# Reordering the seven products at the entry to the second feed-forward, with the last right operand made in quarters

## The diff under test

In unit U of the second feed-forward the products are made in the order 0, 1, 3, 2, 5, 4, and product 0 of unit U+1 goes ahead of product 6. The matmuls that sum the squares stand between the two and no longer use bank 4 for the sample tokens and 6, 7 for the rest, but 2 and 4, 5. Product (U+1, 1) now waits until ScalarE has taken the logarithm, since it writes bank 4. `t4_sum`, `t4_hi` and `t4_lo` work in quarters (four instructions each). Copies, sums and operand splits are put in the order in which the products ask for them; the operands that products need are the same.

```diff
+    ENTRY_AT = (0, 1, 3, 2, 5, 4, 7)
...
         def r_banks(norm):
-            return 0 if norm == 0 else 6
+            return {0: 0, 1: 6, 2: 4, 3: 6}[norm]
...
+            def t4_hi(m):
+
+                act.wait_ge(t4_raw, 2 * KP + 1 + m + 1)
+                act.activation(x_op_hi(1, 6)[:, m, :], x_op_raw(1, 6)[:, m, :], ACT.Copy).then_inc(xop_hi, 1)
...
-                w_op_hi(u + 1, 0)
+                if f == 0:
+                    w_op_hi(u + 1, 0)
                 w_op_hi(u + 1, 1)
                 if f > 0:
                     norm_log(2)
...
+                if m == KP - 1:
+                    first_sum(UNITS, 0, sr[:, 0, :])
+                    x_part_hi(1, 5, 0)
+                    x_part_hi(1, 5, 1)
                 t2_hi(1, m)
-            first_sum(UNITS, 0, sr[:, 0, :])
+            x_part_hi(1, 5, 2)
+            x_part_hi(1, 5, 3)
+            first_sum(UNITS, 3, sr[:, 2, :])
             for m in range(KP):
                 t3_late_hi(m)
-            for m in range(KP):
-                x_part_hi(1, 5, m)
             first_sum(UNITS, 2, sr[:, 1, :])
-            first_sum(UNITS, 3, sr[:, 2, :])
             act.wait_ge(sq_added, (KT - 1) * 2)
             w_op_hi(UNITS, 6)
-            t4_hi(1)
+            w_op_hi(UNITS + 1, 0)
+            for m in range(KP):
+                t4_hi(m)
             first_gate_end(1)
...
                 second_sum(u, v, 4, sr[:, 2, :])
-                t4_lo(f)
-                w_op_lo(u + 1, 0)
+                second_sum(u, v, 5, sr[:, 1, :])
+                t4_sum(0)
+                t4_sum(1)
+                for m in range(KP):
+                    t4_lo(m)
+                    if m < KP - 2:
+                        t4_sum(m + 2)
                 w_op_lo(u + 1, 1)
                 w_op_lo(u + 1, 3)
-                second_sum(u, v, 5, sr[:, 1, :])
                 w_op_lo(u + 1, 4)
                 dve.wait_ge(r_set, 2 * f + 1)
...
             second_sum(UNITS, UP_UNITS, 1, sr[:, 0, :])
+            add_square(2, KT - 1)
+            w_op_lo(UNITS, 6)
+            w_op_lo(UNITS + 1, 0)
             t4_pieces(1, 0, KP)
-            t4_sum(1)
-            w_op_lo(UNITS, 6)
             first_gate_end(1)
...
+            def entry_units():
+
+                u, v = UNITS, UP_UNITS
+                pe.wait_ge(free[SET_A], released[SET_A][g_wo[-2][1]])
+                product(u, 0, ready=True)
+                pe.wait_ge(free[SET_B], released[SET_B][g_wo[-1][1]])
+                product(u, 1, ready=True)
+                product(u, 3, ready=True)
+                pe.wait_ge(act_rd, nth(3, v, 1))
+                product(u, 2, ready=True)
+                pe.wait_ge(act_rd, nth(3, v, 2))
+                product(u, 5, ready=True)
+                pe.wait_ge(act_rd, nth(3, v, 3))
+                product(u, 4, ready=True)
+                product(u + 1, 0)
+                pe.wait_ge(dve_rd, drained(u, 3))
+                norm_means(2)
+                product(u, 6, ready=True)
+                pe.wait_ge(log_set, 2)
+                product(u + 1, 1)
+                up_unit_end(u + 1, v + 1)
```

More of the change, by code:

```diff
@@ L144, in made @@
             idx = {3: 4, 4: 3}.get(idx, idx)
+        if u == UNITS and isinstance(i, int):
+            idx = ENTRY_AT[idx]
+        if u == UNITS + 1 and idx == 0 and isinstance(i, int):
+            idx = -1
         return NPROD * (u - 1) + FIRST_PRODUCTS + idx + 1 + 2 * NPROD * i
@@ L172, in hybrid_trunk @@
     order = [(idx, m) for m in range(KP - 1) for idx in (0, 1, 2)]
-    order += [(0, KP - 1)] + [(3, m) for m in range(KP)] + [(1, KP - 1), (2, KP - 1)]
-    order += [(4, m) for m in range(KP)] + [(5, m) for m in range(KP)]
+    order += [(0, KP - 1)] + [(3, m) for m in range(KP)] + [(1, KP - 1), (5, 0), (5, 1), (2, KP - 1)]
+    order += [(5, m) for m in range(2, KP)] + [(4, m) for m in range(KP)] + [(6, m) for m in range(KP)]
     for n, key in enumerate(order):
         X_OP_AT[1][key] = X_OPS_1 + n + 1
-    for m in range(KP):
-        X_OP_AT[1][6, m] = X_OPS_1 + len(order) + 1
     def t3_at(f, m, late=False):
@@ L1121, in p_hi_round, with t4_hi_whole @@
                 act.activation(hp_hi[:, :, 4 * P * g:4 * P * g + w], p_ps(g)[:, :, 0:w], ACT.Copy).then_inc(p_hi, 1)
[L1123 to L1126 removed]
+            def t4_hi_whole():
+                act.wait_ge(t4_raw, KP + 1)
+                act.activation(x_op_hi(0, 6)[:], x_op_raw(0, 6)[:], ACT.Copy).then_inc(xop_hi, 1)
+            def t4_hi(m):
+                act.wait_ge(t4_raw, 2 * KP + 1 + m + 1)
+                act.activation(x_op_hi(1, 6)[:, m, :], x_op_raw(1, 6)[:, m, :], ACT.Copy).then_inc(xop_hi, 1)
             def first_sum(u, idx, dst, i=0):
@@ L1330, in _ @@
             w_op_hi(1, 6)
-            t4_hi(0)
+            t4_hi_whole()
             first_sum(1, 3, hq[:, 5, :])
@@ L1745, in t4_pieces, with t4_sum_whole, t4_lo_whole, t4_sum @@
                                              ).then_inc(t4_raw, 1)
[L1747 to L1751, removed]
+            def t4_sum_whole():
+                dve.wait_ge(t4_raw, KP)
+                dve.wait_ge(xop_lo, X_OP_AT[0][2, KP - 1])
+                dve.tensor_tensor(x_op_raw(0, 6)[:], x_op_raw(0, 6)[:], x_op_lo(0, 2)[:].bitcast(F32),
                                   ALU.subtract).then_inc(t4_raw, 1)
-            def t4_lo(f):
-                dve.wait_ge(xop_hi, X_OP_AT[f][6, 0])
-                dve.tensor_tensor(x_op_lo(f, 6)[:], x_op_raw(f, 6)[:], x_op_hi(f, 6)[:].bitcast(F32),
+            def t4_lo_whole():
+                dve.wait_ge(xop_hi, X_OP_AT[0][6, 0])
+                dve.tensor_tensor(x_op_lo(0, 6)[:], x_op_raw(0, 6)[:], x_op_hi(0, 6)[:].bitcast(F32),
                                   ALU.subtract).then_inc(xop_lo, 1)
+            def t4_sum(m):
+                dve.wait_ge(t4_raw, KP + 1 + m + 1)
+                dve.wait_ge(xop_lo, X_OP_AT[1][2, m])
+                dve.tensor_tensor(x_op_raw(1, 6)[:, m, :], x_op_raw(1, 6)[:, m, :],
+                                  x_op_lo(1, 2)[:, m, :].bitcast(F32), ALU.subtract).then_inc(t4_raw, 1)
+            def t4_lo(m):
+                dve.wait_ge(xop_hi, X_OP_AT[1][6, m])
+                dve.tensor_tensor(x_op_lo(1, 6)[:, m, :], x_op_raw(1, 6)[:, m, :],
+                                  x_op_hi(1, 6)[:, m, :].bitcast(F32), ALU.subtract).then_inc(xop_lo, 1)
             def r_of(q):
@@ L1766, in second_sum @@
                 dve.wait_ge(prod, made(u, idx, i))
-                dve.wait_ge(act_rd, nth(3, v, {1: 1, 5: 2, 4: 3}[idx], i))
+                copied = {1: 1, 4: 2, 5: 3} if u == UNITS else {1: 1, 5: 2, 4: 3}
+                dve.wait_ge(act_rd, nth(3, v, copied[idx], i))
                 dve.tensor_tensor(two(first), product_of(u, idx), two(first), ALU.add).then_inc(dve_rd, 1)
@@ L2111, in _ @@
             second_sum(1, 1, 1, hq[:, 0, :])
-            t4_sum(0)
+            t4_sum_whole()
             w_op_lo(1, 5)
@@ L2119, in _ @@
                 first_scaled(q)
-            t4_lo(0)
+            t4_lo_whole()
             second_sum(1, 1, 4, hq[:, 5, :])
@@ L2419, in _ @@
                 if m == KP - 1:
-                    t3_late_sum(m)
+                    x_part_lo(1, 5, 0)
+                    x_part_lo(1, 5, 1)
                 t2_lo(1, m)
-                add_square(2, j)
+                if m < KP - 1:
+                    add_square(2, j)
+            x_part_lo(1, 5, 2)
+            x_part_lo(1, 5, 3)
+            t3_late_sum(KP - 1)
             for m in range(KP):
                 t3_late_lo(m)
-            for m in range(KP):
-                x_part_lo(1, 5, m)
             second_sum(UNITS, UP_UNITS, 1, sr[:, 0, :])
+            add_square(2, KT - 1)
+            w_op_lo(UNITS, 6)
+            w_op_lo(UNITS + 1, 0)
             t4_pieces(1, 0, KP)
-            t4_sum(1)
-            w_op_lo(UNITS, 6)
             first_gate_end(1)
@@ L2607, in up_unit @@
                 v = up_before(u)
[L2608 to L2621, removed]
@@ L2622, in up_unit, with up_unit_end @@
-                product(u, 1, i, first)
+                pe.wait_ge(dve_rd, drained(u - 2, 4, i))
+                product(u, 0, i)
+                pe.wait_ge(dve_rd, drained(u - 1, 1, i))
+                product(u, 1, i)
+                up_unit_end(u, v, i)
+            def up_unit_end(u, v, i=0):
                 pe.wait_ge(act_rd, nth(3, v, 1, i))
[L2624 to L2627, removed]
+                product(u, 2, i)
+                pe.wait_ge(dve_rd, drained(u - 1, 3, i))
+                product(u, 3, i)
@@ L2628, in up_unit @@
                 pe.wait_ge(act_rd, nth(3, v, 2, i))
[L2629 to L2632, removed]
+                product(u, 4, i)
                 pe.wait_ge(act_rd, nth(3, v, 3, i))
-                product(u, 5, i, first)
+                product(u, 5, i)
                 pe.wait_ge(dve_rd, drained(u, 2, i))
-                product(u, 6, i, first)
+                product(u, 6, i)
@@ L2712, in ffn @@
                 else:
```

(3 more changed lines are left out.)

3 lines of the change are left out of this document (1 added, 2 removed).

## The computation

```
x = x + concat(y_a, y_b, y_c) @ w_o
h = rms_norm(x, norm_ffn2)
x = x + 0.5 * ((silu(h @ w_ffn2_gate) * (h @ w_ffn2_up)) @ w_ffn2_down)
```

## Baseline

| | |
|---|---|
| three timed runs, median (lowest, highest) | 1968.64 us (1964.01, 1970.42) |
| profiled execution, span from the first to the last instruction | 1962.7 us |
| TensorE matmuls busy | 1926.2 us, 98% of the span |
| VectorE / ScalarE / GpSimd busy | 66% / 38% / 5% |
| mean granted TensorE clock | 0.998 of full speed |

### Profiler output for the unedited kernel

The page is one execution under the profiler, slowest core; times in us unless marked ns, Lnnn a source line. Parts: engine busy times, 40 slices in busy tenths (PEclk is TensorE's granted clock), DMA queues, the critical chain, the costliest instruction groups (busy, mean ns, idle before and its releaser), DMA issues.

```text
span 1962.7 us, 36263 instructions
## 1 busy us (share of the span) xinstructions
PE 1926.2 (98%) x14738; PEld 1904.3 (97%) x14738; DVE 1291.9 (66%) x1815; ACT 748.1 (38%) x1067; POOL 93.9 (5%) x71
## 2 busy tenths in 40 slices
PE   8999999999999999999999999999999999999998
PEld 8899999999999999999999989999999999999997
DVE  6967767667876874244446587676676786868524
ACT  7533333335242454021163363333333352433414
POOL 0000000000000002010041020000000000000121
PEclk9999999999999999999999999999999999999999
DMA  5232232326451532111132032323223255451302
GB/s 198 82 103 81 96 127 81 103 81 226 159 198 39 165 115 75 44 37 29 32 127 72 16 109 87 136 82 103 81 81 130 93 198 191 155 165 39 97 22 88
DMA packets 142829, 203.36 MB, mean 104 GB/s; under 512 B 5760, under 2 KB 116048, under 8 KB 139280
## 3 DMA queue, kind: packets, MB, share of 16 engines
q1 hardware_dynamic: 142736, 202.03, 30.6%
HBM read 147.10 MB, written 54.91 MB: 103 GB/s over the span
## 4 chain that ended last, share of the span: by engine, by line
PE 87%; DVE 7%; ACT 2%; DMA 2%; issue 2%; SPq 0%; DVEq 0%; ACTq 0%
PE ps L2595 61%; PE ps L2533 21%; DMA op_raw<-h_ops 2%; DVE wr_lo L1659 1%; DVE op_lo L1799 1%; DVE xl L2353 1%; PE ps L2649 1%; DVE x L1908 1%; PE ps L2558 1%; PE ps L2866 0%; PE ps L2886 0%; PE ps L2892 0%; PE ps L2761 0%; PE ps L2734 0%; ACT wr_hi L1087 0%
## 5 line engine op out<-in xcount | busy, mean ns | idle before, releaser
L2595 PE MATMUL ps<-op_hi,wr_hi 128*128 128x264 f32 x3640 | 744.4, 286 | 18.2 <-DVE x L1908 8.4
L2595 PE MATMUL ps<-op_lo,wr_hi 128*128 128x264 f32 x3640 | 742.5, 285 | 0.0
L2595 PE MATMUL ps<-op_hi,wr_lo 128*128 128x264 f32 x3640 | 741.9, 285 | 0.0
L2595 PEld LDWEIGHTS ps<-op_hi,wr_hi 128*128 128x128 f32 x3640 | 566.7, 188 | 24.4 <-DVE x L1908 11.2
L2595 PEld LDWEIGHTS ps<-op_lo,wr_hi 128*128 128x128 f32 x3640 | 565.0, 188 | 0.0
L2595 PEld LDWEIGHTS ps<-op_hi,wr_lo 128*128 128x128 f32 x3640 | 564.6, 189 | 0.0
L1087 ACT ACTIVATE wr_hi<-wr_raw 128x512 fp32r<-128x512 f32 (+1 forms) x268 | 164.4, 619 | 375.3 <-DVE wr_raw L1669 155.6
L2533 PE MATMUL ps<-xh,wh 128*128 128x352 f32 x912 | 205.6, 330 | 1.0 <-DVE tg L2463 0.5
L2533 PE MATMUL ps<-xh,wl 128*128 128x352 f32 x912 | 197.7, 322 | 0.0
L1659 DVE TENSOR_TENSOR wr_lo<-wr_raw,wr_hi 128x512 fp32r<-128x512 f32 (+1 forms) x268 | 174.7, 674 | 30.0 <-ACT wr_hi L1087 19.7
L1087 ACT ACTIVATE wr_hi<-wpair 128x512 fp32r<-128x512 f32 (+1 forms) x201 | 123.0, 615 | 147.6 <-PE ps L2595 135.5
(11 more groups left out here) (276 smaller groups left out, 1636.1 us busy)
## 6 DMA issues: line engine op xcount, KB each, us to landing
h_ops<-hq SPq DMA_DIRECT2D x22, 1848.0 KB, 7.0
op_raw<-h_ops SPq DMA_DIRECT2D x28, 1056.0 KB, 8.6
wpair<-in_w_ffn_up SPq DMA_DIRECT2D x22, 1024.0 KB, 5.3
wpair<-in_w_ffn_gate SPq DMA_DIRECT2D x21, 1024.0 KB, 9.0
wpair<-in_w_ffn_down SPq DMA_DIRECT2D x16, 1024.0 KB, 8.1
wst<-in_w_in SPq DMA_DIRECT2D x22, 512.0 KB, 3.8
op_raw<-h_ops SPq DMA_DIRECT2D x14, 792.0 KB, 5.2
wpair<-in_w_ffn_down SPq DMA_DIRECT2D x8, 768.0 KB, 4.5
```

What stands on the lines that cost most here:

```text
L2595: last = pe.matmul(ps[:, out + h, 0:TQ], w_[idx][:, m, :], x_[:, n, h * TQ:h * TQ + TQ], start=idx in (0, 1, 3) and m == 0 and w_ is wr_hi ...
```

## Measured

The kernel needs nearly the same time, 0.18% more.

| | median of 21 runs | lowest |
|---|---|---|
| before | 1968.61 us | 1964.01 us |
| changed | 1971.95 us | 1967.41 us |

The ratio is 1.0018, with a 95% interval of 1.0012 to 1.0025: 2.4 to 4.9 us slower, 3.3 by the medians. (One of the 21 runs of the changed kernel took 4835 us and is not in the ratio.)

What follows compares the result with a forecast made beforehand. The prediction took the entry to be bound by the chain operand 6, logarithm, exponential, silus, copy to hq. Chain +1.8 and clock +1.57 gave +3.4 us on 1968.64, so 1972.0 us, range 1966.5 to 1976.

Steps and rivals of the forecast that it cites:

- the chain: At the entry: operand 6, logarithm, exponential, silus, copy to hq set product (U+1, 2)'s start; forecast 1.8 us later.
- VectorE's list: Full up to operand 6; instructions put ahead delay its last quarter subtraction to 1154.6 against 1150.00, 4.6 us later.
- Table load: ScalarE's load for the logarithm, forecast at 1155.75 against 1153.06, 2.7 us later.
- First silu: ScalarE's first silu comes 3.17 us behind the exponential, against 4.04 before: 0.87 us gained.
- TensorE: At product (U+1, 2): start at 1167.1 against 1165.29, +1.8 us, after waits of 1.6 and 5.8 us.
- the 0.5 us on top: Extra on the chain if GpSimd's weight sums slow both of VectorE's long left operands behind the exponential.
- The clock: Behind the 5.8 us wait before (U+1, 2): one slow stretch, 1.57 us, not hidden; bounds 0 and 3.1 us.
- D: Rival: clock low for two stretches at (U+1, 2), +4.9 us, 1973.5, or 1974.1 with a slow left operand; chance 0.17.
- C: Rival: the chain is late as worked out, but the clock holds or comes back in idle time, 1970.4 us; chance 0.13.
- The prediction's lower bound for the clock: Cost of 0 us at (U+1, 2): the clock stays up, as it did after 3.13 us of idle.

Runs made afterwards that it cites:

- quarters alone: The kernel before with operand 6 in quarters and nothing else; 0.9996 of the kernel before.
- the extra matmuls: Changed kernel with 22 unused matmuls behind product (U+1, 1), filling TensorE's wait for the hq copy; run twice, 0.9996 and 1.0003 of the kernel before.
- both edits: Changed kernel with the chain moved and VectorE's list in another order, together; 1.0026 of the kernel before.
- VectorE's list in another order: Changed kernel, two pieces of operand 6 moved into VectorE's wait for wr_hi, second sum of product 4 behind operand 6's last subtraction; 1.0016 of before.
- the chain moved: Changed kernel, hq copy and left operands ahead of the exponential, VectorE's left operands ahead of scalings by r; 1.0022 of before. Same moves on the kernel before: 1.0042.
- operand 6 whole: Changed kernel with operand 6's subtraction, hi and lo one instruction each, in the new order of products; 1.0012 of the kernel before.
- lo part of 2 first: Kernel with the early sums, VectorE's lo part of left operand 2 of unit U+1 ahead of that of 4; 0.9985 of the kernel before.
- early sums: Kernel with both edits, sums of (U+1, 1) and (U+1, 4) earlier on VectorE, copy of (U+1, 3) behind ScalarE's third silu; 0.9985 of before, 1965.96 us.

## Afterwards

### Why the prediction was right

- **What bounds the entry.** That the waits of 1.43 and 2.88 us lay in the shadow of the chain is shown by the runs: the change took both away and got slower, and the quarters alone took most of the second away, saw it come back before (U+1, 0) and (U+1, 2), and gained nothing. When the chain's items and then the sums behind them were moved, the same order of products gained 0.15%.
- **VectorE's list.** Predicted: last quarter subtracted 4.6 us later. Measured against (U, 0): 24.35 - 19.72 = 4.6. Each item was as priced, the wait for `wr_hi` 0.70 for 0.65.
- **Table load** 2.7 us later predicted, 25.57 - 22.78 = 2.8 measured. **First silu** 0.87 us regained predicted, measured 1.0 (3.03 us behind the exponential, and 4.04 before).
- **TensorE** at (U+1, 2): +1.8 us predicted and measured (36.78 against 35.01). The waits were 1.38 for 1.6 and 5.39 for 5.8 us; GpSimd began at the time of its release, but its four sums ended at 1159.85 in the changed kernel's trace, sooner than I had them, and the second left operand began at 1160.62 and took 0.69 us, so the 0.5 us on top did not come.
- **The clock.** One slow stretch of 1.57 us predicted, 1.7 to 1.8 measured by the count to (U+1, 3) and by the extra matmuls. That the clock would fall was well placed: it fell behind all seven waits of 4.4 us and more at this entry. The size was in part luck. It was the term with the widest bounds and a choice among them, and in the other runs the product behind such a wait lost from 1.4 us (both edits) to 2.4 us (VectorE's list in another order).
- **The median** was forecast at 1972.0 and came at 1971.95; with +2.4 to +4.9 us of interval, that near a hit is chance in its last digits. The rival on the other side, D, lies at the interval's edge; C (+1.8) lies outside it.
- Where my later steps failed: in the runs with the chain moved I took VectorE's list behind the exponential to have room, which the profile of before shows only as long as r comes early; and I priced left operands beside GpSimd at up to 1.16 us each where they took 1.45 and 1.74.

### What to carry to other kernels

A wait of the bounding engine is worth its length only if the next wait behind it is not already due at the same time: before taking one away, find what releases the next two or three and whether it gets later. An instruction put ahead of another on a full in-order engine delays everything released by the second, so the edit that feeds one engine sooner has to be priced on the list that it lengthens. And where several engines meet, order their lists by what the bounding engine asks for next, then look one unit further: the gain came only with the third such move (whether the third alone would do was not tried).

### What the runs showed of the hardware that had not been expected

- VectorE's instructions with two operands in on-chip memory took up to 2.7 times as long beside GpSimd's sums: 1.45 us each in the run with operand 6 whole and 1.74 with both edits, against 0.64; the sums with one operand in PSUM stayed at 0.70. With operand 6 whole this moved the end of the chain by 0.9 us. The Trainium skill, GPSIMD Engine Reference, section Specifications, has GpSimd contend with VectorE instructions that have two SBUF inputs. The traces agree: 1.45 and 1.74 us against 0.64 with two, 0.69 and 0.70 with one.
- The clock does not follow the length of a wait. At the entry it fell behind waits of 1.80 us (lo part of 2 first) and 1.94 us (quarters alone), and stayed up behind 2.13 us (early sums); behind every wait of 4.40 us and more it fell. Even the same wait goes both ways: at the start of the kernel TensorE waits 3.13 us before the first product, and the clock stayed up behind it in the trace of before but fell to 0.50 behind the same wait (3.14 us) in that of the early sums. The prediction's lower bound for the clock rested on that row. At the change of a chunk in the first feed-forward the kernel before waited 2.10 us and kept its clock, while the kernel with the early sums waited 2.01 us and showed 0.57 shortly after:

```profile
490.00:497.00 7.00, 4.99 (x41) 1.00 1.06 378
497.00:501.00 4.00, 4.00 (x23) 0.57 0.32 99
```

  At the entry a fall cost 1.4 to 2.4 us where it lay within one product (4.4 to 5.5 us against 3.03), so such falls may be a part of the 7.8 us over which the runs of before spread; that was not tried.
- Two traces drift apart where their code is the same: from 140 to 469 us, in the loop of the first feed-forward, the changed kernel's trace gained 1.9 us on that of before, with TensorE busy for 190.00 of the 190 us from 110 to 300 in both. Why is open; it is a reason to count from an event near the change.
